# Interleaving independent mat-vec pieces into the steps of a chunked delta-rule recurrence

## The edit

In each of the four recurrence steps of a round, three pieces of the modulation are issued between `vnew` of both heads and `outs` of both heads. The count behind the last `outs` is what is left of the round's 48, so it goes from 18 to 6. All pieces, their order, their weights and their places in PSUM stay the same.

```diff
-                    for fn in ((pq,) if c else ()) + (vnew, outs):
+                    for fn in ((pq,) if c else ()) + (vnew,):
                         each(fn)
+                    fill(3)
+                    each(outs)
                     if c in (1, 2) and r < HEADS // 2 - 1:
                         sumsq(c - 1, r + 1)
...
                 fill(48 * (r + 1) - filled[0])
```

## The program it belongs to

```python
def step(state, inp):                       # one chunk of one head
    q_i, k_i, u_i, w_i, a_i, g_i = inp
    v_new = u_i - w_i @ state
    o = (q_i * jnp.exp(g_i)[..., None]) @ state + a_i @ v_new
    g_last = g_i[..., -1]
    k_dec = k_i * jnp.exp(g_last[..., None] - g_i)[..., None]
    state = state * jnp.exp(g_last)[..., None, None] + k_dec.T @ v_new
    return state, o
...
# second block, independent of everything above
mod = c @ w_ada[l] + b_ada[l]               # (1, 1024) @ (1024, 3072)
shift, scale, gate = jnp.split(mod, 3, axis=-1)
```

## Baseline

| what | value |
| --- | --- |
| three runs, us | 2483.51, 2479.86, 2471.47; median 2479.86 |
| the profiled execution: its time, and the span in the profile | 2473.01 us, 2471.2 us |
| busy share of the span | PE 95%, weight loads 79%, VectorE 69%, ScalarE 46%, GpSimd 36% |
| the four rounds in the trace | about 350 to 580 us from the start |
| idle of the weight loads before `turn_o` of the last round, ended by VectorE | 0.98 us |
| chain of waits: from `r` of the second step to the weight loads of `spread`, round 0 | 386.32 to 404.32 us |
| the same stretch in round 1 | 450.36 to 464.21 us |

### Profiler output for the unedited kernel

One profiled execution on the slowest core, in us unless ns is written; L12 is line 12 of the kernel. 1 busy time (PEld: TensorE's weight loads), 2 busy tenths in 40 slices (PEclk: granted clock), 3 DMA queues, 4 the chain that ended last, 5 costly groups with the idle time before them and its releaser, 6 DMA issues.

```text
span 2471.2 us, 38827 instructions
## 1 busy us (share of the span) xinstructions
PE 2347.9 (95%) x13858; PEld 1960.9 (79%) x13858; DVE 1695.4 (69%) x3032; ACT 1130.6 (46%) x2115; POOL 882.5 (36%) x806
## 2 busy tenths in 40 slices
PE   8999999999999999999999999998888989999997
PEld 6788777777887887789999999876666678866676
DVE  7762245555599687877888767799989973356754
ACT  5433234443333235876655633443433453356653
POOL 4100011221100000017767675778777710125422
PEclk9999998999999999999999999999999989999999
DMA  5322211113322447997998999899999922631241
GB/s 192 94 94 94 96 65 53 53 53 112 103 90 93 142 145 261 412 388 234 357 359 323 323 400 349 315 394 396 396 395 395 389 78 95 183 103 60 65 154 43
DMA packets 171672, 515.51 MB, mean 209 GB/s; under 512 B 25264, under 2 KB 37680, under 8 KB 170640
## 3 DMA queue, kind: packets, MB, share of 16 engines
q1 hardware_dynamic: 120224, 347.75, 39.4%
q0 software_dynamic: 46560, 139.10, 15.4%
q10 hardware_dynamic: 4752, 26.92, 2.7%
HBM read 454.45 MB, written 54.53 MB: 206 GB/s over the span
## 4 chain that ended last, share of the span: by engine, by line
PE 66%; DVE 16%; DMA 10%; issue 3%; POOL 2%; ACT 2%; SPq 0%; DVEq 0%; ACTq 0%
PE ps L2243 65%; DMA work<-hidden 7%; DVE work L1972 3%; DMA ring<-dram_stream 2%; DVE ring_lo L2003 1%; PE ps L2838 1%; DVE act_lo L2010 1%; DMA work<-dram_stream,acts 1%; DVE work L1998 1%; DVE work L1846 1%; DVE work L1838 1%; DVE work L1840 1%; POOL acts L750 1%; POOL work L759 1%; POOL work L824 1%
## 5 line engine op out<-in xcount | busy, mean ns | idle before, releaser
L759 POOL DMA_INDIRECT work<-dram_stream,acts x256 | 339.6, 1327 | 392.4 <-PE ps L2243 232.1
L2243 PE MATMUL ps<-x_hi,down_hi 128*128 128x384 f32 (+1 forms) x1120 | 400.6, 358 | 4.3 <-DVE ring_lo L1818 4.3
L2243 PE MATMUL ps<-x_hi,ring_lo 128*128 128x384 f32 (+1 forms) x1136 | 399.9, 352 | 0.0
L2243 PE MATMUL ps<-x_lo,down_hi 128*128 128x384 f32 (+1 forms) x1120 | 393.8, 352 | 0.0
L1972 DVE SCALAR_TENSOR_TENSOR work<-work,acts 128x1024 f32<-128x1024 f32 x254 | 325.2, 1281 | 20.0 <-DMA work<-dram_stream,acts 14.1
L1123 ACT ACTIVATE down_hi<-ring 128x1024 fp32r<-128x1024 f32 x128 | 135.7, 1060 | 321.2 <-PE ps L2243 320.2
L2243 PE MATMUL ps<-xn_lo,w_hi 128*128 128x512 f32 x704 | 275.7, 392 | 0.0
L2243 PE MATMUL ps<-xn_hi,w_hi 128*128 128x512 f32 x648 | 263.4, 407 | 8.7 <-ACT work L1356 7.1
L2243 PE MATMUL ps<-xn_hi,ring_lo 128*128 128x512 f32 x664 | 261.7, 394 | 0.0
L2243 PE MATMUL ps<-up_hi,act_hi 128*128 128x512 f32 x512 | 212.7, 415 | 48.8 <-DVE act_lo L2010 48.0
L2243 PE MATMUL ps<-work 128*128 128x128 f32 (+8 forms) x2456 | 239.8, 279 | 7.0 <-ACT work L1039 1.6
(11 more groups left out here) (490 smaller groups left out, 4715.2 us busy)
## 6 DMA issues: line engine op xcount, KB each, us to landing
ring<-dram_stream SPq DMA_DIRECT2D x529, 512.0 KB, 6.8
gate_matrix<-work ACTq DMA_DIRECT2D x4, 4096.0 KB, 16.1
work<-gate_matrix SPq DMA_DIRECT2D x16, 1024.0 KB, 17.2
work<-hidden SPq DMA_DIRECT2D x28, 512.0 KB, 15.9
hidden<-acts SPq DMA_DIRECT2D x36, 256.0 KB
look_values<-acts ACTq DMA_DIRECT2D x24, 256.0 KB, 6.1
hidden_looked<-acts SPq DMA_DIRECT2D x44, 128.0 KB
hidden<-work SPq DMA_DIRECT2D x20, 256.0 KB
```

The lines of the kernel that those rows point to most:

```text
L759: pool.indirect_dma_start(ROW[:, n % ROWS, :], None, up_rows, bass.IndirectOffsetOnAxis(ap=ROW_IDX[:, 1 - second, col:col + 1], axis=0))\
L2243: return nc.tensor.matmul(o, lhsT, rhs, start=start, stop=stop, skip_group_check=True)
```

## Expected

The prediction took the recurrence steps as bound by a chain across engines, not throughput. Steps adding 2.4 to 4.0 us, less 1 us won in round 0, gave about plus 2 us: 2481 us, range 2470 to 2491.

## On the chip

New time over old: 1.0068, so slower.

The changed kernel takes 2497.86 us (median of 7 runs, 2483.30 to 2502.23), the kernel before 2479.86 us (7 runs, 2471.36 to 2501.60). The ratio is 1.0068, with a 95% interval from 1.0038 to 1.0098: slower, and outside the predicted range of 2470 to 2491 us.

A forecast was written before the change was run, and what follows sets the result against it.

The forecast's parts named there:

- the sum: Whole kernel: later steps plus saving at the end give plus 1.4 to 3 us, about 2, or 0.1%.
- The steps were bound by a chain with a narrow slot: Recurrence steps: no throughput bound, a chain TensorE, VectorE, TensorE, ScalarE, `outs`; slot 0.33 us from `vnew` to `outs`.
- Each step 0.15 to 0.25 us later, 2.4 to 4.0 us in all: Sixteen recurrence steps: moved pieces take about 0.25 us, slack is 0.1 us, and VectorE passes the delay on.
- a slack of 0.1 us: Slot before `outs` of head 0: `vnew` holds TensorE some 0.2 of 0.33 us, leaving 0.1 us.
- Nothing to be won at the end in rounds 1 to 3: Behind the last outputs: `spread` waits for VectorE 0.93 and 0.23 us in rounds 1 and 2; round 3 likewise.
- One microsecond won in round 0: End of round 0: pieces on the path take 2.23 us at half clock; two thirds are 1.5, 1 counted.
- The clock as an unlikely tail: Half-clock stretch as in round 0 in three more rounds: 12 us on top of 4; all slower outcomes 0.07.
- the price (2496 us): Kernel time if the half-clock stretch of round 0 came into three more rounds: about 2496 us.

## Review

### Why the prediction was wrong

The prediction gave 2481 us and a chance of 0.07 to a slowdown over 0.5%. It had the sign of the sum right and missed its size. The changed kernel took 2497.86 us against 2479.86, ratio 1.0068 [1.0038, 1.0098].

**The main cause** is that TensorE spends longer at the lower of its two clocks, 1.2 GHz (half clock), on top of a direct delay in the recurrence steps. The median time at half clock in a whole run went from 114 to 160 us. Over two sets of runs of the kernel before (27 and 23), a microsecond more at half clock went with 0.34 and 0.30 us more of run time, so these 46 us are an estimated 14 to 16 us; the direct delay, summed over steps that ran at full clock, is about 5.3 us. Together that is slightly more than the 18.0 us measured. In the profiled executions the time at half clock within the four rounds went from 34 to 102 us. Most of it lies in the inversion levels (the many small products ahead of the steps), whose instructions are unchanged: `lt` and the levels took 122.3 us instead of 101.1. In rounds 1 to 3 those stretches begin at a wait of TensorE of 2.13 us. When spare products filled that wait, the changed kernel went from 2497.86 to 2476.75 us and the kernel before from 2479.28 to 2467.35 us. So about 9 of the 18 us between the two kernels went away with these stretches, with a few microseconds of noise on each median. Of the 9.4 us that stayed, about 5.3 are the direct delay; the rest fits what was left of the difference in half clock (99 against 86 us).

**The steps were bound by a chain with a narrow slot: right for the slot.** Three pieces between new values and outputs move the outputs of head 0 from 0.33 to 0.74 us behind the new values of head 1.

**Each step 0.15 to 0.25 us later, 2.4 to 4.0 us in all: mis-sized, and not alike in all steps.** In the last round, at full clock, a step grew from 4.33 to 4.85 us, by 0.52. In the other three rounds, where sums of squares for the next round follow the outputs of the second and third step, the first of the four steps grew by 0.46 us, the second by 0.09, the third and the last by 0.27 each. The sum is about 5.3 us. The estimate took the average pace of a long run of pieces, 36 passes in 1.49 us, and subtracted a slack of 0.1 us. In the trace the six passes begin only 0.42 us after the new values of head 1, and the outputs begin 0.32 us later. There was no slack: in the kernel before, the weight loads of `outs` started 0.27 us after those of `vnew`, right behind them. With a direct delay of 5.3 us alone the kernel would have come to about 2485 us, an estimate from these rows, and inside the predicted range of 2470 to 2491 us.

**Nothing to be won at the end in rounds 1 to 3: right.** The next operation, `spread`, waited for VectorE for 0.93 us in round 1 before the change and for 1.62 us after it.

**One microsecond won in round 0: there, and too small to be seen in the time.** With 12 of the last 18 pieces left out and nothing else changed, the stretch from the last product with the state to `spread` in round 0, at half clock in both, took 6.38 us instead of 7.17. The kernel took 2481.54 us against 2479.28 us, ratio 1.0015 [0.9990, 1.0041].

**The clock as an unlikely tail: the step that failed.** The prediction named half clock as its strongest way to be slower and came near with the price (2496 us). That was in part luck, since it put the stretches in the recurrence steps, as in round 0 of the trace before, and left the inversion levels out; and it gave every slowdown over 0.5% together a chance of 0.07. In the traces the levels hold 50 of the 68 us that were added at half clock, the steps 10. The trace before had shown how they start: in rounds 1 to 3 the granted clock fell to 0.50 at the wait of 2.13 us for VectorE and was back after 10.2, 3.4 and 3.4 us. In the changed kernel it was back after 6.8, 30.7 and 30.7 us, the last two only 5 to 7 us behind the levels. The Trainium skill, page "TensorE: Matmul & The Clock Gate", section "A second HAM failure mode: psum-queue depth-cycling", tells of a kernel whose short idle times between groups of matmuls send the clock back and forth. That agrees with the falls here. The section "Part 1: The HAM clock gate (the "warmup" mystery)" of that page says that sustained activity brings the full clock back. By the trace that isn't enough here: over 30 us the rows show matmuls busy for 5.00 of 5.00 us, at 0.50. The measurement decides. The small products (64 x 64 weights, 32 or 64 columns) do not explain it alone, as in the kernel before the clock came back in the middle of the same ones.

**Which half of the change did it: the pieces in the steps.** Spare products of the same shape in the steps, with all 18 pieces kept at the end, gave 2498.33 us against 2476.92 us. It need not be products: one ScalarE operation per step, which lengthened a step of the last round by 0.14 us (about 3 us in all 16 steps), gave 2498.03 us. The same kind of operation at the end of the round gave 2484.71 us (two of them) and 2476.90 us (six), beside 2478.16 us; the traces show that these delayed the end of the last round only.

**What stays open** is how a step that is a few tenths of a microsecond longer keeps the clock low in levels that come later. Two explanations are untested against each other: that TensorE's work in the steps gets less dense, and that every later round starts later against whatever sets the clock (a round before the last grows by 1.09 us at full clock with the pieces, by 0.74 us with the ScalarE operation, and not at all with the operations at its end). The kernel with two operations at the end is 6.5 us slower than the kernel before although in its trace the path grows by 0.47 us only, so the clock also shifts by a few microseconds of run time for reasons that no run here isolates.

### What to carry to other kernels

Work that hides "for free" between two links of a chain can cost more than its own time if the next link was already lined up behind the last: 0.32 us of pieces cost 0.52 us of a step in the last round, and 0.09 and 0.27 us in the steps of the other rounds where more work of TensorE followed. Measure the gap in the slot itself, not the average pace of the work to be moved, add up the steps by kind, and move nothing away from an end that waits for another engine. Where a stage runs near a change of TensorE's clock, look at every wait of TensorE ahead of dense small products: filling three waits of 2.13 us with products nobody reads made the kernel before 11.9 us faster. And where the kernel's own runs scatter by 1% with the clock, a change of 0.1% on paper needs a wide range.

### What the runs showed of the hardware

- The clock of TensorE can stay at half for 30.7 us while the engine is busy all the time, through levels of small products and 5 to 7 us beyond them (twice in the trace of the changed kernel). It need not: in the kernel before it was back after 10.2, 3.4 and 3.4 us among the same products. In levels that ran at half clock 5 us held 99 matmul records instead of 164. For round 3 the levels cost 33.34 us with 24.0 us of them at half clock and 25.66 us with 3.4: 0.37 us lost per microsecond at half clock, less than the 0.5 that the clock alone would suggest, as the levels hold waits too. Over 27 runs of the kernel before it is 0.34 us.
- One ScalarE operation of 0.20 us in a step cost 0.14 us of a step of the last round, about 3 us over all 16 steps, and 21.1 us of run time.
- Three products with a single column of weights, two passes each, hold TensorE for 0.32 us when their results go to rows 0, 32 and 64 of PSUM in turn, and for 0.75 us when all go to row 0 (600.43 to 600.75 in the changed kernel, 604.08 to 604.83 with the spare products).
- In round 0 the changed kernel's TensorE stood still for 2.29 us (the first row below) for nothing that the profile shows, and the clock fell right behind it; the trace before has no such stop, and no fall there. The stop stands at the same place, for 0.93 to 2.29 us, in seven of the ten traces (the second row is of the changed kernel with the spare products in the wait), and in these seven, and in no other, the clock falls in the levels of round 0, for 3.4 to 23.9 us. What causes the stop is open; one trace of each kernel does not show whether the change does.

```profile
368.84 0.38 PE L2243 MATMUL ps<-work 64*64 64x64 f32 x5 [2.29 <-issue]
```

```profile
367.89 0.38 PE L2243 MATMUL ps<-work 64*64 64x64 f32 x5 [0.93 <-issue]
```
